# Key pages of layer one loaded in quadrants and turned by VectorE, in a two-layer decoder step

## The edit

A key page is loaded in four column quarters, each to 32 partitions: partition `32 a + j`, segment `t` gets columns `256 a` to `256 a + 255` of position `32 t + j`. VectorE turns all 32x32 blocks of a page in place. Then each 32-partition quadrant holds 32 of a head's 64 dimensions in its rows, and the scores come from row tiles of 64 (`y`: heads 0 to 7, heads 8 to 15) times four column tiles (samples), with eight steps in the sum in place of four, straight out of the slot. `KT`, the copies to it and the transposes on TensorE are gone; `big` becomes two further slots for key chunks (`side`). Chunks 0 to 4 go to five slots ahead of the stage, chunks 0 and 1 requested before the fourth block of `w_in0`; of later chunks SyncE requests one half and GpSimd the other. `qb0` and the new keys are laid out anew (`kn0`). The weights turned by TensorE in the prompt's attention are kept in another tile (`PTp0`). The eight state copies are requested in the feed-forward part of layer one.

```diff
--- before.py
+++ after.py
...
+        side = big[:].rearrange("p (s n) -> p s n", s=2)
...
+        kn0 = pq[:, 2048:2304].rearrange("p (i n) -> p i n", i=8)
...
+        vc_t = sb("vc", NB * KVW)
+        vc = vc_t[:].rearrange("p (b n) -> p b n", b=NB)
+        PTp0 = vc_t[:, 0:768].rearrange("p (b n) -> p b n", b=2)
...
+            plan.append((("k0", cc), k_s[0], cc + 1))
+            if cc == 4:
...
+        for cc in range(2):
+            plan.insert(4 + cc, plan.pop(7 + cc))
+
+        EARLY_TURNS = {12: (0,), 13: (1, 2), 14: (3, 4), 15: (5,)}
...
+            if name[0] == "k0":
+                return 16 if name[1] < 5 else 8
+            return {"v0": 4, "gu": 2, "cmp": NPG, "k1": NPG // 2 + 1, "v1": NPG // 2 + 1}.get(name[0], 1)
+
+        sided = [e for e in ringed if e[0][0] == "k0" and e[0][1] % 5 < 2]
+        wide = [e for e in ringed if e[0][0] not in ("k1", "v1") and e not in sided]
...
+            if name in [e[0] for e in sided]:
+                n = [e[0] for e in sided].index(name)
+                return [sided[n - 2]] if n >= 2 else []
...
+        def page_jobs0(slot, cc, quarters):
+            c = cache_kv0[0].rearrange("g s two h d -> g s two (h d)")
+            return [(bl, 4 * (cc // 8) + bl, cc % 8,
+                     [(slot[32 * a:32 * a + 32, bl * D:(bl + 1) * D].rearrange("p (t n) -> p t n", t=4), c, a) for a in quarters])
+                    for bl in range(4)]
...
+        def request_k0(eng, slot, cc, quarters, landed_in):
+
+            for _, b, pg, parts in page_jobs0(slot, cc, quarters):
+                at_page = page(eng, b, pg)
+                for dst, c, a in parts:
+                    src = c[at_page, :, 0, a * 256:(a + 1) * 256].rearrange("g (t j) n -> (g j) t n", t=4)
+                    eng.dma_start(dst, src).then_inc(landed_in, 16)
...
             def decode_k0():
                 pe.wait_ge(qb_d[0], 1)
-                for cc in range(17):
-                    if cc < 16:
-                        src = take(pe, "k0", cc)
-                    for pp in range(4):
-                        for p in range(2 * pp, 2 * pp + 2) if cc < 16 else ():
-                            i = cc * 8 + p
-                            if i >= 3:
-                                pe.wait_ge((k_a, k_d)[(i - 3) % 2][0], (i - 3) // 2 + 1)
-                            elif i == 0:
-                                pe.wait_ge(a_oe[0], 8)
-                            for bl in range(4):
-                                last = turn(ps[5 + i % 3][:, bl * P:(bl + 1) * P], src[:, bl * D + p * P:bl * D + (p + 1) * P])
-                            last.then_inc(k_p[0], 1)
-                        if cc >= 1:
-                            c = cc - 1
-                            g, pg = c // 8, c % 8
-                            if c in (8, 12) and pp == 0:
-                                pe.wait_ge(r_sg, (c - 4) // 4)
-                            if c in (8, 12) and pp == 2:
-                                pe.wait_ge(r_ps[0], (c - 4) // 4)
-                            pe.wait_ge(k_a[0], c * 4 + pp + 1)
-                            pe.wait_ge(k_d[0], c * 4 + pp + 1)
-                            for p in range(2 * pp, 2 * pp + 2):
-                                for bl in range(4):
-                                    last = mm(ps[(p // 4) * 2 + pg // 4][32 * bl:32 * bl + 32, (pg % 4) * P:(pg % 4 + 1) * P],
-                                              qb0[:, 4 * g + bl, p, :], KT[:, c % 2, p, bl * P:(bl + 1) * P],
-                                              start=p % 4 == 0, stop=p % 4 == 3)
-                                last.then_inc(k_s[0], 1)
-                        if (cc, pp) in EARLY_TURNS:
-                            turn_weights0(0, EARLY_TURNS.index((cc, pp)))
-                    if cc == 8 or cc == 16:
-                        g = cc // 8 - 1
+                pe.wait_ge(a_oe[0], 8)
+                for cc in range(16):
+                    g, pg = cc // 8, cc % 8
+                    src = slot_of(("k0", cc))
+                    if cc in (8, 12):
+                        pe.wait_ge(r_sg, (cc - 4) // 4)
+                        pe.wait_ge(r_ps[0], (cc - 4) // 4)
+                    pe.wait_ge(k_t, 4 * (cc + 1))
+                    for i in range(8):
+                        for bl in range(4):
+                            keys = src[:, bl * D:(bl + 1) * D].rearrange("p (t c j) -> p c t j", t=4, c=8)
+                            for y in range(2):
+                                last = mm(ps[2 * y + pg // 4][32 * bl:32 * bl + 32, (pg % 4) * P:(pg % 4 + 1) * P],
+                                          qb0[64 * y:64 * y + 64, 4 * g + bl, i, :], keys[64 * y:64 * y + 64, i, :, :],
+                                          start=i == 0, stop=i == 7)
+                    last.then_inc(k_s[0], 1)
+                    for i in EARLY_TURNS.get(cc, ()):
+                        turn_weights0(0, i)
+                    if pg == 7:
                         if g == 1:
                             pe.wait_ge(r_te[0], 6)
-                        for p in range(8):
+                        for i in range(8):
                             for bl in range(4):
-                                last = mm(ps[4][32 * bl:32 * bl + 32, (p // 4) * 32:(p // 4) * 32 + 32], qb0[:, 4 * g + bl, p, :],
-                                          kT[:, p, TP:T], start=p % 4 == 0, stop=p % 4 == 3)
+                                for y in range(2):
+                                    last = mm(ps[4 + 2 * y][32 * bl:32 * bl + 32, 0:32], qb0[64 * y:64 * y + 64, 4 * g + bl, i, :],
+                                              kn0[64 * y:64 * y + 64, i, :], start=i == 0, stop=i == 7)
                         last.then_inc(k_n[0], 1)
...
-            def keep_k0(lo, hi):
+                    if h == 9:
+                        turn_k0(4, 5)
+
+            def turn_k0(lo, hi):
                 for cc in range(lo, hi):
-                    for p in range(1, 8, 2):
-                        i = cc * 8 + p
-                        dve.wait_ge(k_p[0], i + 1)
-                        if cc >= 2:
-                            dve.wait_ge(k_s[0], 8 * (cc - 2) + p + 1)
-                        v.tensor_copy(KT[:, cc % 2, p, :], ps[5 + i % 3][:, :]).then_inc(k_d[0], 1)
+                    src = take(dve, "k0", cc)
+                    for bl in range(4):
+                        page_rows = src[:, bl * D:(bl + 1) * D]
+                        v.transpose(page_rows, page_rows).then_inc(k_t, 1)
...
             norm_rows(0)
             dve.wait_ge(s_const, 80)
             norm_rope(0)
+            turn_k0(0, 4)
             prompt0()
-            keep_k0(0, 9)
+            turn_k0(5, 8)
             scores0(0)
-            keep_k0(9, 10)
+            turn_k0(8, 9)
             blocks0(0)
-            keep_k0(10, 11)
+            turn_k0(9, 10)
             sticks0(0)
-            keep_k0(11, 12)
+            turn_k0(10, 11)
             soft0(0)
-            keep_k0(12, 14)
+            turn_k0(11, 13)
             sum_w1(0)
-            keep_k0(14, 16)
+            turn_k0(13, 16)
...
+                    if l == 0 and n < NB:
+                        pool.dma_start(flat_win[n, 0:WIN - NQ, :], flat_state[n, NQ:WIN, :]).then_inc(s_out, 16)
...
+            for quad in range(4):
+                y, a = quad // 2, quad % 2
                 for e in range(2):
-                    h = 2 * (p % 4) + e
-                    last = nc.gpsimd.tensor_copy(qb0[e * 64:e * 64 + 64, :, p, h * NQ:(h + 1) * NQ],
-                                                 qT[e * 64:e * 64 + 64, p, TP:T].rearrange("p (b q) -> p b q", q=NQ))
+                    for dh in range(2):
+                        f, i = 64 * e + 32 * dh, 2 * e + dh
+                        h = 4 * a + e
+                        nc.gpsimd.tensor_copy(kn0[32 * quad:32 * quad + 32, i:i + 5:4, :],
+                                              kT[f:f + 32, 4 * y + 2 * a:4 * y + 2 * a + 2, TP:T])
+                        for j in range(2):
+                            last = nc.gpsimd.tensor_copy(qb0[32 * quad:32 * quad + 32, :, i + 4 * j, (h + 2 * j) * NQ:(h + 2 * j + 1) * NQ],
+                                                         qT[f:f + 32, 4 * y + 2 * a + j, TP:T].rearrange("p (b q) -> p b q", q=NQ))
             last.then_inc(qb_d[0], 1)
 
-            for b in range(NB):
-                pool.dma_start(flat_win[b, 0:WIN - NQ, :], flat_state[b, NQ:WIN, :]).then_inc(s_out, 16)
-
             for name, _, _ in ringed:
+                if name[0] == "k0" and name[1] >= 5:
+                    for _, freed, value in freed_before(name):
+                        pool.wait_ge(freed, value)
+                    request_k0(pool, slot_of(name), name[1], range(2, 4), s_half[place[name]])
                 if name[0] != "cmp":
                     continue
                 for _, freed, value in freed_before(name):
```

(90 more changed lines are left out.)

7 lines of the change are left out of this document (removed).

## The program it belongs to

```python
D_MODEL, HEAD_DIM, N_HEADS = 1024, 64, 16
DEC_BATCH, DEC_SEQ, PAST_LEN, PAGE_SIZE = 8, 4, 1024, 128
# cache_kv0 (1, N_POOL, PAGE_SIZE, 2, N_HEADS, HEAD_DIM)

def even_layer_mixer(xn, q0, past, w_in, g_q, g_k, w_out):
    ...
    q_mb = rope(rms_norm(q[:, :, H_SB:], g_q), pos)
    k_mb = rope(rms_norm(k[:, :, H_SB:], g_k), pos)
    ...
    kv = append_rows(past, new_kv, MOBA_BLOCK)
    o_sb = stick_breaking_attention(q_sb, kv[:, :, 0, :H_SB], kv[:, :, 1, :H_SB], q0)
    o_mb = moba_attention(q_mb, kv[:, :, 0, H_SB:], kv[:, :, 1, H_SB:], q0)
    o = jnp.concatenate([o_sb, o_mb], axis=2).reshape(B, T, N_HEADS * HEAD_DIM)
    return o @ w_out, new_kv

# in both: z[b,h,q,k] = sum over d of q[b,q,h,d] * k[b,k,h,d]
z = jnp.einsum('bqhd,bkhd->bhqk', qc, k, preferred_element_type=jnp.float32) * scale
...
past0 = [gather_pages(cache_kv0[j]) for j in range(N_EVEN)]      # rows = pool[page_table]
```

## The kernel as it stood

| | us |
|---|---|
| timed runs, median (lowest to highest) | 1332.13 (1329.81 to 1332.33) |
| profiled execution | 1333.2 |
| its span | 1331.5 |
| TensorE busy in the span | 1248.0 (94%) |
| VectorE busy | 747.0 (56%) |
| ScalarE busy | 283.2 (21%) |
| GpSimd busy | 245.2 (18%) |
| first and last score matmul of `decode_k0` (start) | 163.1, 270.9 |

### One profiled run, no edit

How to read it: one execution, slowest core, us unless ns; L and a number is a source line. 1 busy time by engine, 2 the same in 40 slices (tenths; PEclk the granted TensorE clock), 3 DMA queues, 4 the chain that set the end, 5 groups by cost and what they waited for, 6 DMA issues and landing times.

```text
span 1331.5 us, 25474 instructions
## 1 busy us (share of the span) xinstructions
PE 1248.0 (94%) x9860; PEld 991.4 (74%) x9860; DVE 747.0 (56%) x1580; ACT 283.2 (21%) x691; POOL 245.2 (18%) x327
## 2 busy tenths in 40 slices
PE   7997898958999899999999999998889899999998
PEld 4454576726788688899999965565545479999998
DVE  1904745674568551576875529466434318778744
ACT  2123634421111111100000011356633310000000
POOL 1103000043334311111211111043113121111100
PEclk9998999979999999999999999989989999999999
DMA  8327798897767772353526432462147655444451
GB/s 295 139 100 263 253 326 287 270 259 243 220 180 253 243 247 71 122 174 127 185 92 213 165 137 70 131 177 64 53 139 240 214 189 166 142 153 144 131 174 37
DMA packets 151068, 236.07 MB, mean 177 GB/s; under 512 B 10627, under 2 KB 113283, under 8 KB 150531
## 3 DMA queue, kind: packets, MB, share of 16 engines
q1 hardware_dynamic: 138914, 203.09, 46.7%
q0 software_dynamic: 7872, 29.26, 6.9%
q10 hardware_dynamic: 4160, 2.10, 0.6%
HBM read 229.09 MB, written 13.64 MB: 182 GB/s over the span
## 4 chain that ended last, share of the span: by engine, by line
PE 81%; DVE 6%; ACT 4%; SPq 3%; DMA 3%; issue 2%; POOL 0%; ACTq 0%; DVEq 0%
PE ps L836 21%; PE ps L615 12%; PE ps L864 11%; PE ps L575 9%; PE ps L913 7%; PE ps L802 5%; PE ps L814 2%; PE ps L726 2%; DMA ring<-in_cache_kv 2%; PE ps L1079 2%; SPq L554 2%; ACT big L1222 2%; PE ps L778 2%; PE ps L621 2%; SPq L439 1%
## 5 line engine op out<-in xcount | busy, mean ns | idle before, releaser
L615 PE MATMUL ps<-ring,xT 128*128 128x512 f32 (+1 forms) x384 | 158.6, 569 | 1.1 <-DMA ring<-in_w_in 1.1
L913 PEld LDWEIGHTS ps<-big,proj 128*128 128x128 f32 x896 | 129.3, 190 | 9.9 <-issue 8.7
L913 PE MATMUL ps<-big,proj 128*128 128x168 f32 (+1 forms) x896 | 134.6, 308 | 0.4 <-ACT qT L1222 0.4
L615 PEld LDWEIGHTS ps<-ring,xT 128*128 128x128 f32 x384 | 69.4, 190 | 78.5 <-issue 76.5
L836 PE MATMUL ps<-kT,proj 128*128 128x144 f32 x960 | 124.2, 286 | 0.0
L836 PEld LDWEIGHTS ps<-kT,proj 128*128 128x128 f32 x960 | 120.3, 190 | 0.0
L575 PE MATMUL ps<-ct,ring 128*128 128x128 f32 x704 | 100.5, 284 | 9.9 <-DVE big L1700 4.9
L1222 ACT ACTIVATE big<-ps 128x512 f32<-128x512 f32 (+2 forms) x158 | 84.4, 552 | 110.7 <-PE ps L575 109.9
L575 PEld LDWEIGHTS ps<-ct,ring 128*128 128x128 f32 x704 | 76.8, 143 | 40.5 <-issue 25.3
L2225 POOL TENSOR_TENSOR big<-rows 128x576 f32<-128x576 f32 x22 | 51.0, 2316 | 261.5 <-DVE rows L1818 228.1
L836 PE MATMUL ps<-xT,ring 128*128 128x144 f32 x640 | 84.9, 286 | 0.0
(11 more groups left out here) (312 smaller groups left out, 2065.9 us busy)
## 6 DMA issues: line engine op xcount, KB each, us to landing
ring<-in_cache_kv SPq DMA_DIRECT2D x128, 512.0 KB, 5.8
ring<-in_w_gu SPq DMA_DIRECT2D x44, 1024.0 KB, 7.7
ring<-in_w_in SPq DMA_DIRECT2D x11, 2048.0 KB, 8.3
ring<-in_w_down SPq DMA_DIRECT2D x16, 1408.0 KB, 6.3
ring<-in_cache_kv SPq DMA_DIRECT2D x128, 128.0 KB, 3.9
ring<-in_cache_kv POOLq DMA_DIRECT2D x128, 128.0 KB, 3.7
ring<-in_w_out SPq DMA_DIRECT2D x4, 2048.0 KB, 10.1
ring<-in_state_win SPq DMA_DIRECT2D x16, 512.0 KB, 5.3
```

The costliest lines, as they stand in the source:

```text
L615: last = mm(ps[b + t][:, 0:w], xT[:, k, t * P:(t + 1) * P], src[:, k, :], start=k == 0, stop=k == KD - 1)
L913: last = mm(cmp_out(u, si, n), w, XS[(4 * kp + si) % XB][:, o, 0:n], start=o == 0, stop=o == 7)
```

## Expected

TensorE was taken to bound layer one's key stage, and transfers to bound it after the change. A gain of 26 to 30 us less 4 us of added cost gave 1307 us, between 1290 and 1326 us.

## Measured

Slower: a run takes 1.0% more time than it did.

The changed kernel is slower. In four timed runs it took 1346.44 us (1344.41 to 1347.81), the kernel before on the same chip 1332.23 us (1329.81 to 1335.10); the ratio is 1.0101, with a 95% interval of 1.0074 to 1.0128. The profiled executions have spans of 1346.1 us and 1331.5 us.

A forecast was written before the change was run, and what follows sets the result against it.

The forecast's parts named there:

- A chunk costs TensorE 2.3 to 4.7 us: Layer one's key stage: without transposes, a chunk's scores take 2.3 to 4.7 us of TensorE instead of 6.4 us.
- 23 MB at 280 to 349 GB/s take 66 to 82 us: Layer one's key stage: its 11 remaining chunks, 23 MB, transfer in 82 us at 280 GB/s or 66 us at 349.
- the strongest way to the other side: Key-page transfers in 32 partitions and 1 KB pieces run at half rate: stage 165 us, kernel about 1385; slower given 0.09.
- VectorE's cost: Turning key pages takes about 1.3 us a page, 5.2 us a chunk; in the stage 58 us, plus 15 other.
- Plus 4 us for the chunk turned inside the prompt's attention: The fifth chunk is turned while VectorE is 28.3 of 36 us busy in the prompt's attention, adding 4 us.
- The value stage follows the key pages and the gain stays: After the key stage, the next phase moves up too; TensorE, 187 of 200 us busy from 300 us, keeps the gain.
- The transfer that lands at 295.85 us: The phase after the key stage starts on this transfer, which follows the key pages in the queues and moves up too.
- The state copies cost nothing in the feed-forward part: State copies moved to the feed-forward stage leave the busiest stretch and add no time there.

## Afterwards

### Why the prediction was wrong

The prediction was a gain of 25 us, 1307 us in a range of 1290 to 1326; the kernel took 1346.44 us against 1332.23.

**Main cause.** The key stage of layer one, relieved of its transposes on TensorE, was bound by two things that hold each other up. One is the transfer of key pages in quarters of 32 partitions and 1 KB pieces: the DMA engines were fully busy and brought 214 to 256 GB/s, where they brought 280 at a busy share of 0.80 to 0.84 before. The other is TensorE's instruction supply: the scores take 128 matmul instructions and as many weight loads per chunk, TensorE executes them in 2.05 us at full clock, and then it waited, mostly 2.5 to 4.8 us, for the next 16,384 bytes of instructions, 45.6 us in all on the score matmuls. With pages loaded in whole 4 KB rows the kernel took 1337.0 us; with half as many matmuls of twice the columns 1344.9 us; with both 1324.2 us, 22 us less than the changed kernel (20 us by the ratios to the kernel before, 0.9950 and 1.0101) and 8 us less than before the change. The two meet in VectorE, which works 51.5 to 52 us without a break from the first scores it takes to the last page it turns; late pages and late instructions both delay the moment when it can start, 219.5 us in the changed kernel and 202.5 us with both edits. A second cause, apart from the stage: seven key chunks left the three-slot ring, so everything behind them moved by one slot, and the first block of layer two's output weights came into a slot that waits for the last value pages. TensorE idled 6.5 us for it; with the slots dealt out as before the kernel took 1339.2 us, and with this and the two other edits together 1313.0 us. (The kernels with whole rows or half the matmuls compute other scores; they show costs only.)

**"A chunk costs TensorE 2.3 to 4.7 us" failed.** The matmul time was right (2.05 us at 2.4 GHz, the end of the range that went with row tiles running side by side), but the step counted only matmuls. A chunk is 256 instructions, where it was 192 before, and their supply was the term left out. From 192 to 216 us one block of 256 instructions came every 7.8 to 8.2 us, so a chunk cost TensorE about 8 us, more than the 6.4 us of before. The lower granted clock does not explain the loss: the kernel with both edits had it too (0.57 to 0.74 from 180 to 260 us) and was 22 us faster. The Trainium skill, "Runtime: NRT & Kernel Launch", section "Instruction fetch mechanics", says that an engine's instructions are refilled in 16 KiB blocks of 256 and that crossing a block boundary is mostly hidden. The blocks agree with this trace; hidden they were only while TensorE worked about 8.5 us on one, before the change, and not at 2.05 us.

**"23 MB at 280 to 349 GB/s take 66 to 82 us" was mis-sized, and the strongest way to the other side, 1 KB pieces in 32 partitions at half the rate, had the right mechanism.** From first request to last landing it was 169.8 to 266.6 us, 97 us, part of which the transfers waited for slots. A 1 KB piece took a DMA engine 71.9 ns, against 47.4 ns per KB for the 4 KB rows of before: a rate lower by a third (by a quarter for the half that GpSimd requested, 64.3 ns per KB), not by half as the counter-case had it. That rates seen with 4 KB rows hold for pieces spread in another way was assumed without a row for it. The counter-case's 1385 us does not follow from its own terms either: a stage of 165 us from 162 us on, scored by about 335 in place of 270 us, would add 65 us and give about 1397 us.

**VectorE's cost was right, its place in the order was not.** A page was turned in 1.20 us (estimated 1.3). But VectorE takes the scores of the first four samples before it turns the ninth chunk, so TensorE's late instructions kept it idle 16 us, and it then had 51.8 us of work in one piece up to 271 us. The prediction set 58 and 15 us of work beside 75 us of transfers as if they overlapped freely. With both stage edits VectorE was still full from 202.5 to 254 us, which is the likely reason that that kernel stopped at 1324 us; it is not shown, as no run took this away.

**"Plus 4 us for the chunk turned inside the prompt's attention" was right locally and nothing at the end.** Its four transposes took 4.62 us and moved the first page scores; with the chunk turned later these began 6.7 us earlier, and the kernel took 1344.9 us. The sum also counted these 4 us twice, once in the stage's start near 162 us and once as "4 us more"; that moves the forecast by 4 us and explains none of the miss.

**"The value stage follows the key pages and the gain stays" held as a rule for losses and gains, with absorption.** The value stage began 17.7 us late and the output projection 11.9 us late. The transfer that lands at 295.85 us was not its start, as the prediction had it, but a wait of 14.5 us inside it; this wait shrank to 4.3 us after the change, and behind it the two kernels were 9.9 us apart in place of 17.7. The step fell only because there was no gain to keep.

**"The state copies cost nothing in the feed-forward part" was right.** Output projection to down projection took 186.5 us against 186.4.

**What was not looked for** is the ring behind the changed stage. The prediction followed the time from stage to stage and took later stages as unchanged, while a list's length modulo three decided which slot the output weights got.

Settled is that quadrant transfers and instruction count together cost the stage its gain, and that the slot is a separate cost of 6 us (ratio 1.0101 to 1.0057) to 11 us (1324.2 to 1313.0 us, or 9.5 us by the ratios, once the stage was faster). With all three edits the kernel is at 1313.0 us, still 6 us above the forecast of 1307; VectorE's order is the candidate that was not tested. Open is which property of the quadrant transfers is slow, the 1 KB pieces, the 32 partitions or the fourfold requests, since one edit changed all three. The shape alone is not enough: ahead of the stage, from 80 to 120 us, the same pieces took 56.2 ns each, with SyncE alone requesting and the DMA engines 0.67 busy at most. Two requesting engines alone are not enough either: with whole rows SyncE's took 190.5 ns and GpSimd's 173.8 ns per 4 KB from 170 to 260 us. How much of the slow instruction supply is due to the full DMA engines is open too: TensorE's pauses ended 4.6 and 4.8 us apart up to 181 us, with the DMA engines 0.62 busy from 167 to 180 us, and 6.2 to 8.4 us apart from there to 219 us, with the engines full and the clock lower. With pages in whole rows the instruction packets started 5.7 to 7.0 us apart from 176 to 213 us, which speaks for a share of the transfers' shape in it.

### What to carry to other kernels

When work leaves the engine that binds, price three things next: the bytes per second of the transfer shape that replaces the old one, the instructions per microsecond that the freed engine now wants, and the order in which another engine serves both loads and results. Two such limits can each hide the other, so an edit that removes one may show almost nothing: try them together before calling either harmless. And when an entry leaves a ring of slots, follow the first user of each slot behind it; what it waits for changes with the count.

### What was not expected of the hardware

- TensorE's instruction supply is visible: one packet of 16,384 bytes for 128 float32 matmul instructions of the score form and their weight loads, and pauses of mostly 2.5 to 4.8 us when they execute in 2 to 4.4 us. Halving the matmuls took the pauses on score matmuls from 45.6 to 0.6 us.
- 1 KB pieces are not slow as such. The feed-forward weights, also 1 KB pieces but over 128 partitions, took a DMA engine 51.1 ns each from 575 to 700 us of the same execution; the key pieces to 32 partitions took 56.2 ns ahead of the key stage and 71.9 ns in it. The load beside them differed too, so this is no clean comparison.
- The granted clock stood at its lower level, 1.2 GHz, from 1072.4 to 1082.6 us, beginning 2 us into the 6.5 us of idle time that ended at 1076.8 us (not from 1083 to 1093 us, as was expected before the run with the slot put back); with the slot put back there was no such stretch.
- The clock also makes profiles of one kernel family differ by chance: in layer two's attention of the prompt three stretches at 1.2 GHz lie between 883 and 916 us in the profiles of the kernel before, of the one with pages in whole rows and of the one with half the matmuls, and a single one between 885 and 919 us in those of the changed kernel and of the one with both edits. A difference of some 5 us between single profiles is therefore not read as an effect of an edit here; the timed ratios decide.
